# Row maxima of the short query tiles: a pass of ones on the shift matrices in place of spare rows of the low-key pass

## The chip, the cores and the metric

The kernel runs on one core of one Trainium2 chip. The metric is the device time of one execution in microseconds. The figure for the kernel before is the median of three runs. A profile is taken of one further execution; its span is the time from the first to the last recorded instruction.

## The reference, cut to what matters

The reference is one layer of a transformer with four parallel mixers and a feed-forward part, on 1024 tokens of width 1024 in float32. The change concerns the attention mixer. It has 8 heads of 64 dimensions in 2 groups of 4; a group shares its keys and values. For each query tile of 128 tokens three attentions are computed and summed with gates:

```
sc = q . kc * scale         # compressed keys, 63 of them
ss = q . ksel * scale       # selected blocks; here all blocks are selected, so all causal keys
sw = q . kw * scale         # a window of 512 keys
o  = gate0 * softmax(sc) vc + gate1 * softmax(ss) vs + gate2 * softmax(sw) vw
```

A softmax needs a shift per query row, so that the exponential doesn't overflow. The kernel takes the row's maximum.

## The kernel before, in words

**Order of the stages.** Projections of query, key and value come first, then attention (about 170 to 465 us), then the gates, the other mixers, the merge, the output projection and the feed-forward part. Every float32 product is made from a high and a low part in a 32-bit format for TensorE, so a product is two or three matmuls.

**Tasks and units.** A task is one query tile i of one group g with one of three branches: "slc" (all causal keys, i+1 key blocks of 128), "win" (at most 5 blocks) and "cmp" (the compressed keys, one block). There are 2 x 8 x 3 = 48 tasks. Group 0 takes its tiles from 7 down to 0 and group 1 from 0 up to 7, so the short tiles stand in the middle: 1, 0, 0, 1. A unit is one key block of a task; there are 148. Tile 0 has one unit in each branch, tile 1 has 2, 2 and 1.

**What a unit does.** TensorE computes the scores transposed, keys on partitions and 4 x 128 queries on columns, into PSUM bank 3 or 4 (function scores, lines 2747 to 2775): the high keys against the query tile, a mask in bfloat16 where the block needs one, and the low keys. The query tile holds the high half of the queries on partitions 0 to 63 and the low half on 64 to 127. ScalarE takes the exponential (line 1462) and copies its high part (1465), VectorE makes the low part (2055), and three units later TensorE multiplies with the values (lines 2796 to 2798). When a task is complete, ScalarE evacuates its output (1475), TensorE turns it (2903), VectorE gates it (2120 to 2127), GpSimd sums the three branches (1194), and TensorE turns the sum back (2914).

**Where the row's maximum comes from.** The same scores are first computed untransposed in pieces of up to 512 columns (function rows, 2687 and 2690), and VectorE reduces them to the negated maximum of each query (1954). GpSimd spreads the maxima over a diagonal, a shift matrix of 128 x (4 x 128) for each task (function make_shift, 1138); three of them exist at a time, and six sets of maxima. A matmul of ones on that matrix puts the shift of each query on every partition.

For cmp that matmul goes straight into the scores (2771). For slc and win it is done once for a task (row_product, 2781): it takes a turn of bank 3 or 4 of its own, two units ahead of the task (ROW_LEAD), and ScalarE copies 32 of its rows into the spare rows of a second query tile, q_row (shift_row, 1426). q_row has the high queries on partitions 0 to 63 (row_heads, 1421), the shifts of slc on 64 to 95 and those of win on 96 to 127. The low keys carry 1/32 in the rows 64 and up that belong to the branch. So the low-key pass on 96 or 128 rows adds the shift without a matmul of its own (2775).

**Order.** attention_slots writes the order out: slot u has unit u, the values of unit u-3, one or two pieces of a later task, and, where due, a row product, a copy of heads, shift matrices, a transpose of a complete task, a sum and a final transpose. Each engine runs through the slots in its own program, and semaphores count the steps: s_done the score units and row products of TensorE, exp_done the exponentials and row copies of ScalarE, shift_done the shift matrices. A turn of bank 3 or 4 waits until ScalarE has read the turn two before.

Of the kernel before, what the change touches and what calls it, by code (L numbers as in the profile page):

```python
# [15 lines left out]
P = 128  # L16
# [3 lines left out]
HD = 64  # L20
# [93 lines left out]
def after(eng, semaphore, base, n):  # L114


    if n > 0:
        eng.wait_ge(semaphore, base + n)
# [65 lines left out]
HIGH_LAST, HEADS_LAST = 7, 9  # L184
# [4 lines left out]
def attention_tasks():  # L189

    tasks = []
    for g in range(GROUPS):
        for i in TILE_ORDER[g]:
            first = max(0, i - WIN // P)
            tasks.append((i, "slc", 0, (i + 1) * P, i + 1, g))
            tasks.append((i, "win", first * P, (i + 1 - first) * P, i + 1 - first, g))
            tasks.append((i, "cmp", 0, CW, 1, g))
    return tasks


def attention_pieces(keys):

    pieces = []
    for c in range(0, keys, HALF):
        w = min(HALF, keys - c)
        heads = min(REP, HALF // w)
        heads = REP if heads == REP else 2 if heads >= 2 else 1
        pieces += [(r, heads, c, w) for r in range(0, REP, heads)]
    return pieces

LAG = 3
LEAD = 12
RING = 4

MAXIMA = 6
SHIFTS = 3
ROW_LEAD = 2


def attention_slots(tasks):


    units = [(n, j) for n, t in enumerate(tasks) for j in range(t[4])]
    first_cmp, second_slc = 2, 3
    order = list(range(first_cmp)) + [second_slc, first_cmp] + list(range(second_slc + 1, len(tasks)))
    pieces = [(n,) + p for n in order for p in attention_pieces(tasks[n][3])]
    first_unit = [units.index((n, 0)) for n in range(len(tasks))]
    last_unit = [first_unit[n] + tasks[n][4] - 1 for n in range(len(tasks))]  # L230
    slots, at = [], EARLY
    early = [(p,) + pieces[p] for p in range(EARLY)]
    turn_at = [last + LAG + 2 for last in last_unit]
    final_at = [min(turn_at[n] + 2, turn_at[n + 2] - 1) if n + 2 < len(tasks) else turn_at[n] + 2
                for n in range(2, len(tasks), 3)]
    final_at[0] = max(final_at[0], KEYS_1 + 2)
    for u in range(len(units) + LAG + 4):
        lead = LEAD + max(0, u - len(units) // 2) // 9
        slot = dict(n=u, pieces=[], unit=None, values=None, turn=None, sum=None, final=None, evacuate=None, row=None, heads=None, shifts=[])
        ahead = units[min(u, len(units) - 1)][0] + MAXIMA - 1  # L240
        while at < len(pieces) and pieces[at][0] <= ahead and (tasks[pieces[at][0]][1] != "cmp" or u > KEYS_0 + 2) and (
                first_unit[pieces[at][0]] <= u + ROW_LEAD + 2 or at <= u + lead and len(slot["pieces"]) < (1 if 0 < u <= KEYS_0 else 2)):
            slot["pieces"].append((at,) + pieces[at])
            at += 1
        if u < len(units):
            slot["unit"] = (u,) + units[u]
        if LAG <= u < len(units) + LAG:
            slot["values"] = (u - LAG,) + units[u - LAG]
        for n, first in enumerate(first_unit):
            if tasks[n][1] != "cmp" and n and max(first - ROW_LEAD, 0) == u:  # L250
                slot["row"] = n
            if n % 3 == 0 and n and u == (HEADS_LAST + 1 if n == 3 else first_unit[n - 3]):
                slot["heads"] = n // 3
        for n, last in enumerate(last_unit):
            if last + LAG == u:
                slot["evacuate"] = n
            if turn_at[n] == u:
                slot["turn"] = n
                slot["sum"] = n if n % 3 else None
            if n % 3 == 2 and final_at[n // 3] == u:  # L260
                slot["final"] = n // 3
        slots.append(slot)
    assert at == len(pieces)
    unit_at, row_at, at = {}, {0: 0}, 1
    ready = [0] * len(tasks)
    for slot in slots:
        for piece in slot["pieces"]:
            ready[piece[1]] = slot["n"]
    read = [first_unit[n] if t[1] == "cmp" else max(first_unit[n] - ROW_LEAD, 0) for n, t in enumerate(tasks)]
    for n in range(1, len(tasks)):  # L270
        ready[n] = max(ready[n], ready[n - 1], read[n - SHIFTS] if n >= SHIFTS else 0)
        slots[ready[n]]["shifts"].append(n)
    for slot in slots:
        if slot["unit"]:
            unit_at[slot["unit"][0]] = at
            at += 1
        if slot["row"] is not None:
            row_at[slot["row"]] = at
            at += 1
    return early, slots, last_unit, len(units), len(pieces), unit_at, row_at, at  # L280


def build(nc, x, norm1_g, w_in, conv_a_w, qk_norm_g, cmp_pe, cmp_w1, cmp_w2, pool_w, pool_scale,
          sgu_norm_g, sgu_w, sgu_b, w_branch, w_o, norm2_g, w_up, conv_ff_w, w_down, out):
    tasks = attention_tasks()
    early, slots, last_unit, UNITS, PIECES, unit_at, row_at, SCORES = attention_slots(tasks)
# [10 lines left out]
    with ExitStack() as ctx:  # L297
# [350 lines left out]
        def q_tile(g, t):  # L648
            return q_ring[t][:, :, :] if g else qT[:, :, t * P:(t + 1) * P]
# [10 lines left out]
        def cmp_mask(i, keys):  # L660
            at = (TT - 1 - i) * PER_TILE
            return cmask[:, at:at + keys]
# [422 lines left out]
        def _(pool):  # L1085
# [45 lines left out]
            def make_shift(n):  # L1131
                pool.wait_ge(max_done, piece_end[n])
                if tasks[n][3] > HALF:
                    pool.wait_ge(both_done, both_at[n] + 1)
                if n >= SHIFTS:
                    read = row_at[n - SHIFTS] if n % 3 < 2 else unit_at[last_unit[n - SHIFTS]]
                    pool.wait_ge(s_done, read + 1)
                nc.gpsimd.tensor_tensor(shift[:, n % SHIFTS, :, :], ident[:, :].unsqueeze(1).broadcast_to([P, REP, P]),
                                        nmx[:, n % MAXIMA, 0, :].unsqueeze(2).broadcast_to([P, REP, P]),
                                        ALU.mult).then_inc(shift_done, 1)  # L1140
# [33 lines left out]
            for slot in slots:  # L1174
# [12 lines left out]
                if slot["sum"] is not None:  # L1187
# [5 lines left out]
                    o, other = (o_gated[:, n % 4, :] for n in (3 * i, 3 * i + b))  # L1193
# [1417 lines left out]
        def _(pe):  # L2611
# [83 lines left out]
            for T in range(NTILES):  # L2695
                g, t = divmod(T, TT)
# [4 lines left out]
                for k in range(KT):  # L2701
# [19 lines left out]
                    first, last = k == 0, k == KT - 1  # L2721
# [24 lines left out]
            def scores(u, n, j):  # L2746

                i, kind, k0, keys, blocks, g = tasks[n]
                turn = unit_at[u]
                if j == 0 and kind == "cmp":  # L2750
                    pe.wait_ge(shift_done, n + 1)
                elif j == 0:
                    pe.wait_ge(exp_done, row_at[n] + 1)
                after(pe, exp_done, 0, turn - 1)
                q = q_tile(g, i)
                if kind == "cmp":
                    kh, kl, mask = kcAB[g][:, 0, :], kcAB[g][:, 1, :], cmp_mask(i, P)
                else:
                    at = k0 + j * P
                    kh, kl = (kAB[g][:, 2 * (kind == "win") + a, at:at + P] for a in range(2))  # L2760
                    mask = tri[:, :] if j == blocks - 1 else None
                    if kind == "win" and i >= WIN // P and j == 0:
                        mask = wstart[:, :]
                o = bank[:, 3 + turn % 2, :]
                nc.tensor.matmul(o, kh, q, start=True, stop=False)  # L2765
                if mask is not None:
                    nc.tensor.matmul(o, mask, identb[:, :].unsqueeze(1).broadcast_to([P, REP, P]), start=False,
                            stop=False)
                if kind == "cmp":
                    nc.tensor.matmul(o, kl, q, start=False, stop=False)  # L2770
                    nc.tensor.matmul(o, ones[:, :], shift[:, n % SHIFTS, :, :], start=False,
                                     stop=True).then_inc(s_done, 1)
                else:
                    used = 96 if kind == "slc" else P
                    nc.tensor.matmul(o, kl[0:used, :], q_row[n // 3 % 2][0:used, :, :], start=False, stop=True).then_inc(s_done, 1)  # L2775
# [92 lines left out]
            for slot in slots:  # L2868
                if slot["n"] == KEYS_0:
                    pe.wait_ge(keys_scaled, 4)  # L2870
                    compress_turn(0)
                if slot["n"] == LAG:
                    pe.wait_ge(evk_done, LAST)
# [17 lines left out]
                if slot["unit"]:  # L2891
                    scores(*slot["unit"])
# [4 lines left out]
                if slot["turn"] is not None:  # L2897

                    n = slot["turn"]
# [127 lines left out]
            for q in range(BK):  # L3027
# [9 lines left out]
                for t in MIXED[q]:  # L3037
# [6 lines left out]
                    for g4 in range(BK):  # L3044
                        o = bank[:, 4 + t % 4, g4 * P:(g4 + 1) * P]
# [59 lines left out]
            for step in range(STEPS):  # L3105
# [9 lines left out]
                for t in range(4):  # L3115
                    o, cols = bank[:, 4 * (m % 2) + t, :], slice(t * P, (t + 1) * P)
# [29 lines left out]
```

## Time and profile before

| | |
|---|---|
| median of three runs | 1942.8 us (1942.13 to 1942.84) |
| profiled execution | 1944.07 us, its span 1942.3 us |
| TensorE busy (its weight loads) | 1914.5 us, 99% (1563.5 us, 80%) |
| VectorE busy | 1219.4 us, 63% |
| ScalarE busy | 843.0 us, 43% |
| GpSimd busy | 475.8 us, 24% |
| units of tiles 1, 0, 0, 1 | about 306 to 337 us |

PE is TensorE's matmuls and PEld its weight loads; DVE is VectorE, ACT ScalarE, POOL GpSimd. A matmul's recorded time runs to its modelled end and overlaps the next, so its cost is read from the distance between starts. A weight load usually starts beside the matmul before its own.

### The profile page before, as it was taken

To read this page: it belongs to the slowest core of one execution; us is meant where nothing else is said; L and a number is where in the kernel's file an instruction comes from. 1 tells how busy PE (TensorE), PEld (TensorE's weight loads), DVE (VectorE), ACT (ScalarE), POOL (GpSimd) and SP (SyncE) were. 2 spreads that over 40 slices of the span, in tenths; PEclk is the share of its full clock that TensorE was granted. 3 is DMA by queue.
4 is the path that set the end of the run, shared out by engine and by line. 5 is a ranking of instruction groups with operands and counts; after the bars stand their busy time and mean duration, and the time that the engine had idled before them with its cause. 6 is when DMAs were issued, how large, how long until landed. Compare 5 with 4: busy or idle time off the path is not lost.

```text
span 1942.3 us, 24805 instructions
## 1 busy us (share of the span) xinstructions
PE 1914.5 (99%) x9095; PEld 1563.5 (80%) x9095; DVE 1219.4 (63%) x1995; ACT 843.0 (43%) x1468; POOL 475.8 (24%) x380
## 2 busy tenths in 40 slices
PE   7999999999999999999999999999999999999999
PEld 7997666667888888888888888887888888888887
DVE  6857788987633553334683536449665666667974
ACT  4535788886433333342122222334434343444442
POOL 2002234322222332220000000002543544425620
PEclk9999999999999999999999999999999999999999
DMA  6300000011333133336512313402332423357342
GB/s 173 64 1 1 1 1 1 1 44 33 116 106 115 44 87 109 108 109 222 167 51 69 100 44 120 151 3 85 125 109 87 125 89 106 101 205 249 107 141 87
DMA packets 176502, 177.68 MB, mean 91 GB/s; under 512 B 25900, under 2 KB 135678, under 8 KB 176382
## 3 DMA queue, kind: packets, MB, share of 16 engines
q1 hardware_dynamic: 174813, 175.71, 29.0%
q8 instruction: 73, 1.20, 0.3%
q10 hardware_dynamic: 1568, 0.39, 0.1%
q14 instruction: 48, 0.39, 0.1%
HBM read 132.82 MB, written 43.25 MB: 91 GB/s over the span
## 4 chain that ended last, share of the span: by engine, by line
PE 89%; DVE 7%; ACT 2%; issue 1%; DMA 1%; POOL 0%; SPq 0%; DVEq 0%; ACTq 0%
PE bank L2803 14%; PE bank L2804 14%; PE bank L2805 14%; PE bank L2947 4%; PE bank L2945 4%; PE bank L2946 4%; PE bank L3059 4%; PE bank L3118 4%; PE bank L3122 4%; PE bank L3120 4%; PE bank L2687 2%; PE bank L2765 2%; PE bank L2796 1%; PE bank L2798 1%; PE bank L2797 1%; PE bank L2775 1%
## 5 line engine op out<-in xcount | busy, mean ns | idle before, releaser
L2060 DVE TENSOR_TENSOR pair_l<-raw,pair_h 128x512 fp32r<-128x512 f32 x68 | 59.3, 873 | 109.5 <-ACT pair_h L1412 109.5
L2803 PE MATMUL bank<-t_h,block_h 128*128 128x512 f32 x320 | 124.9, 390 | 0.7 <-DVE block_l L2060 0.7
L2804 PE MATMUL bank<-t_l,block_h 128*128 128x512 f32 x320 | 124.5, 389 | 0.0
L2805 PE MATMUL bank<-t_h,block_l 128*128 128x512 f32 x320 | 124.5, 389 | 0.0
L2803 PE MATMUL bank<-d_h,pair_h 128*128 128x512 f32 x320 | 124.5, 389 | 0.0
L2804 PE MATMUL bank<-d_l,pair_h 128*128 128x512 f32 x320 | 124.5, 389 | 0.0
L2805 PE MATMUL bank<-d_h,pair_l 128*128 128x512 f32 x320 | 124.5, 389 | 0.0
L2060 DVE TENSOR_TENSOR block_l<-raw,block_h 128x512 fp32r<-128x512 f32 x68 | 66.8, 986 | 90.9 <-ACT block_h L1412 90.9
L3118 PE MATMUL bank<-right_h,left_h 128*128 128x512 f32 x308 | 119.9, 389 | 0.2 <-DVE right_l L2521 0.2
L3122 PE MATMUL bank<-right_h,left_l 128*128 128x512 f32 x308 | 119.8, 389 | 0.0
L3120 PE MATMUL bank<-right_l,left_h 128*128 128x512 f32 x308 | 119.8, 389 | 0.0
L2803 PE MATMUL bank<-actT_h,block_h 128*128 128x512 f32 x304 | 118.7, 391 | 0.3 <-DVE block_l L2060 0.3
L2803 PE MATMUL bank<-actT_h,pair_h 128*128 128x512 f32 x304 | 118.6, 390 | 0.0
L2804 PE MATMUL bank<-actT_l,pair_h 128*128 128x512 f32 x304 | 118.3, 389 | 0.0
L2805 PE MATMUL bank<-actT_h,block_l 128*128 128x512 f32 x304 | 118.3, 389 | 0.0
L2805 PE MATMUL bank<-actT_h,pair_l 128*128 128x512 f32 x304 | 118.3, 389 | 0.0
L2804 PE MATMUL bank<-actT_l,block_h 128*128 128x512 f32 x304 | 118.3, 389 | 0.0
L2055 DVE TENSOR_TENSOR pT_l<-pT,pT_h 128x512 fp32r<-128x512 f32 x148 | 115.0, 778 | 4.4 <-ACT pT_h L1465 4.1
L1216 POOL TENSOR_TENSOR side<-raw,side 128x512 f32<-128x512 f32 x40 | 52.0, 1300 | 244.4 <-DVE pair_l L2060 149.1
L1954 DVE TENSOR_REDUCE nmx<-bank 128x1 f32<-128x512 f32 (+4 forms) x154 | 97.0, 635 | 19.0 <-PE bank L2690 17.8
L1462 ACT ACTIVATE pT<-bank 128x512 f32<-128x512 f32 x148 | 87.8, 593 | 40.3 <-PE bank L2775 29.4
L1412 ACT ACTIVATE pair_h<-side 128x512 fp32r<-128x512 f32 x80 | 50.4, 630 | 115.3 <-PE bank L2805 115.3
(418 smaller groups left out, 5235.4 us busy)
## 6 DMA issues: line engine op xcount, KB each, us to landing
raw<-in_w_in SPq DMA_DIRECT2D x60, 512.0 KB, 4.8
raw<-in_w_up SPq DMA_DIRECT2D x44, 512.0 KB, 5.2
left_raw<-spilled SPq DMA_DIRECT2D x77, 256.0 KB, 2.7
gates_kept<-kept SPq DMA_DIRECT2D x32, 512.0 KB, 2.6
spilled<-spill_s SPq DMA_DIRECT2D x44, 256.0 KB, 2.0
sig_all<-gates_kept SPq DMA_DIRECT2D x20, 512.0 KB, 3.3
raw<-in_w_branch SPq DMA_DIRECT2D x16, 512.0 KB, 4.0
block<-in_w_down SPq DMA_DIRECT2D x6, 1024.0 KB, 7.1
```

What stands on the lines that cost most here:

```text
L1462: nc.scalar.activation(pT[:, u % RING, :], bank[:, 3 + at % 2, :], ACT.Exp).then_inc(exp_done, 1)
L1954: nc.vector.tensor_reduce(nmx[:, n % MAXIMA, c // HALF, r0:r0 + heads], bank[:, 7 if at < EARLY else at % 2, 0:heads * w].rearrange("p (r ...
L2055: nc.vector.tensor_tensor(pT_l[:, u % RING, :], pT[:, u % RING, :], pT_h[:, u % RING, :].bitcast(F32), ALU.subtract).then_inc(ptl_done, 1)
L2060: nc.vector.tensor_tensor(operand_l(n), pair_source(n), operand_h(n).bitcast(F32), ALU.subtract).then_inc(pair_low, 1)
L2803: nc.tensor.matmul(out, wh, b[0][:, kt, :], start=start and kt == 0, stop=False, skip_group_check=seeded)
L2804: nc.tensor.matmul(out, wh, b[1][:, kt, :], start=False, stop=False, skip_group_check=seeded)
L2805: ins = nc.tensor.matmul(out, wl, b[0][:, kt, :], start=False, stop=stop and kt == 3, skip_group_check=seeded)
L2945: nc.tensor.matmul(o, wh(k), ah(k)[:, cols], start=k == 0, stop=False)
L2946: nc.tensor.matmul(o, wh(k), al(k)[:, cols], start=False, stop=False)
L3118: nc.tensor.matmul(o, left_h[:, slot, cols], right_h[:, slot, :], start=p == 0 and not chained, stop=False, skip_group_check=chained)
L3120: nc.tensor.matmul(o, left_h[:, slot, cols], right_l[:, slot, :], start=False, stop=False, skip_group_check=chained)
L3122: ins = nc.tensor.matmul(o, left_l[:, slot, cols], right_h[:, slot, :], start=False, stop=p == MID - 1, skip_group_check=chained)
```

## The change

A task is now direct if it is cmp, as before, or if its query tile is 0 or 1. The units of direct tasks take the shift by a matmul of ones on the shift matrix inside each unit. Their low-key pass runs on the query tile itself; for slc and win on partitions 0 to 63 alone, for cmp on all 128. The row products and row copies of these tasks and the copies of heads of these tiles are no longer issued. A shift matrix is held until the last unit of its task has read it, where it was held until the row product.

```
+SHORT = 2
+def direct(task):
+    return task[1] == "cmp" or task[0] < SHORT
...
-            if tasks[n][1] != "cmp" and n and max(first - ROW_LEAD, 0) == u:
+            if not direct(tasks[n]) and n and max(first - ROW_LEAD, 0) == u:
                 slot["row"] = n
-            if n % 3 == 0 and n and u == (HEADS_LAST + 1 if n == 3 else first_unit[n - 3]):
+            if n % 3 == 0 and n and not direct(tasks[n]) and u == (HEADS_LAST + 1 if n == 3 else first_unit[n - 3]):
                 slot["heads"] = n // 3
...
-    read = [first_unit[n] if t[1] == "cmp" else max(first_unit[n] - ROW_LEAD, 0) for n, t in enumerate(tasks)]
+    read = [last_unit[n] if direct(t) else max(first_unit[n] - ROW_LEAD, 0) for n, t in enumerate(tasks)]
...
-                    read = row_at[n - SHIFTS] if n % 3 < 2 else unit_at[last_unit[n - SHIFTS]]
+                    read = unit_at[last_unit[n - SHIFTS]] if direct(tasks[n - SHIFTS]) else row_at[n - SHIFTS]
                     pool.wait_ge(s_done, read + 1)
...
-                if j == 0 and kind == "cmp":
+                if j == 0 and direct(tasks[n]):
                     pe.wait_ge(shift_done, n + 1)
...
-                if kind == "cmp":
-                    nc.tensor.matmul(o, kl, q, start=False, stop=False)
+                if direct(tasks[n]):
+                    used = P if kind == "cmp" else HD
+                    nc.tensor.matmul(o, kl[0:used, :], q[0:used, :, :], start=False, stop=False)
                     nc.tensor.matmul(o, ones[:, :], shift[:, n % SHIFTS, :, :], start=False,
                                      stop=True).then_inc(s_done, 1)
```

Over the whole kernel that is 8 row products, 8 row copies and 4 copies of heads less, and 12 matmuls of ones more; 12 low-key passes run on 64 rows where they ran on 96 or 128.

## Rows read from the trace of the kernel before

**Rows 1.** The page: busy us (share of the span) and instructions.
```profile
PE 1914.5 (99%) x9095; PEld 1563.5 (80%) x9095; DVE 1219.4 (63%) x1995; ACT 843.0 (43%) x1468; POOL 475.8 (24%) x380
```

**Rows 2.** Busy us by window: PE, PEld, DVE, ACT, POOL; clock, DMA share, GB/s.
```profile
300.00:320.00 20.00, 20.00 (x121) 14.50 (x120) 14.02 (x33) 18.07 (x32) 10.25 (x10) 1.00 0.00 1
320.00:345.00 25.00, 23.96 (x136) 15.75 (x135) 23.70 (x54) 21.60 (x40) 13.21 (x13) 1.00 0.00 1
345.00:370.00 25.00, 24.72 (x136) 16.65 (x135) 21.98 (x50) 21.69 (x40) 8.53 (x8) 1.00 0.00 1
```

**Rows 3.** By line: row products, row copies, shift matrices; ns min/median/max, first and last start.
```profile
L2781 PE MATMUL bank<-shift,ones x32: 388/393/475, 172.5 to 446.2; 128*128 128x512 f32 x32
...
L1426 ACT ACTIVATE q_row<-bank x32: 588/590/593, 173.1 to 447.0; 32x512 fp32r<-32x512 f32 x32
...
L1138 POOL TENSOR_TENSOR shift<-ident,nmx x48: 1036/1369/1491, 171.3 to 439.3; 128x512 fp32r<-128x512 f32 x48
```

**Rows 4.** Order of time, TensorE, a unit without mask: start us, us.
```profile
359.34 0.39 PE L2765 MATMUL bank<-q_tile,kAB 128*128 128x512 f32 x1
359.57 0.39 PE L2775 MATMUL bank<-q_row,kAB 96*128 96x512 f32 x1
359.80 0.39 PE L2796 MATMUL bank<-pT_h,vc_h 128*65 128x512 f32 x1
...
361.18 0.40 PE L2765 MATMUL bank<-q_tile,kAB 128*128 128x512 f32 x1
```

**Rows 5.** Order of time, around the transposes of 63 compressed keys.
```profile
232.25 0.39 PE L2798 MATMUL bank<-pT_h,v_l 128*65 128x512 f32 x1
...
232.57 0.20 PEld L2659 LDWEIGHTS bank<-ident,ckd 63*128 63x128 f32 x2 [0.41 <-issue]
...
232.83 0.63 PE L2687 MATMUL bank<-kcAB,qT 128*128 128x64 f32 x4
```

**Rows 6.** Order of time, around a matmul with 63 weight columns.
```profile
213.58 0.40 PE L2798 MATMUL bank<-pT_h,v_l 128*65 128x512 f32 x1
...
213.81 0.41 PE L2903 MATMUL bank<-ident,oT 65*128 65x65 f32 x4
...
214.15 0.43 PE L2654 MATMUL bank<-w,h 128*63 128x128 f32 x2
...
214.52 0.50 PE L2687 MATMUL bank<-kAB,qT 128*128 128x512 f32 x1
...
214.85 0.39 PE L2765 MATMUL bank<-qT,kAB 128*128 128x512 f32 x1
```

**Rows 7.** Order of time, TensorE's waits from 330 to 352 us.
```profile
330.48 0.40 PE L2781 MATMUL bank<-shift,ones 128*128 128x512 f32 x1
331.05 0.43 PE L2903 MATMUL bank<-ident,oT 65*128 65x65 f32 x4 [0.18 <-DVE o_gated L2127]
331.30 0.42 PE L2687 MATMUL bank<-kAB,q_tile 128*128 128x384 f32 x1
...
334.74 0.40 PE L2798 MATMUL bank<-pT_h,vc_l 128*65 128x512 f32 x1
335.55 0.43 PE L2903 MATMUL bank<-ident,oT 65*128 65x65 f32 x4 [0.41 <-DVE o_gated L2127]
336.27 0.44 PE L2914 MATMUL bank<-ident,o_gated 128*128 128x128 f32 x2 [0.28 <-POOL o_gated L1194]
...
350.59 0.40 PE L2798 MATMUL bank<-pT_h,v_l 128*65 128x512 f32 x1
351.27 0.44 PE L2903 MATMUL bank<-ident,oT 65*128 65x65 f32 x4 [0.28 <-DVE o_gated L2127]
```

**Rows 8.** Order of time: a sum, two shift matrices and VectorE's low part beside them.
```profile
327.88 0.74 POOL L1194 TENSOR_TENSOR o_gated<-o_gated 128x256 f32<-128x256 f32 x1 [1.53 <-DVE o_gated L2127]
328.58 2.49 POOL L1138 TENSOR_TENSOR shift<-ident,nmx 128x512 fp32r<-128x512 f32 x2
...
328.65 1.52 DVE L2055 TENSOR_TENSOR pT_l<-pT,pT_h 128x512 fp32r<-128x512 f32 x1
```

## The prediction

> **What bounds the kernel now.** I read the page's list of busy times first. The reader is to see that TensorE is the bound nearly everywhere: 99% of the span busy [rows 1]. The change touches only the attention stage, and in it the stretch in which the units of query tiles 1, 0, 0, 1 run, one after the other, from 306 to 337 us. So the second view is the busy time by window [rows 2]. From 300 to 320 us TensorE has no idle time at all; from 320 to 345 it is idle for 1.04 us of 25, VectorE is at 23.70 of 25 and ScalarE at 21.60; from 345 to 370 TensorE is idle for 0.28. No view gives the loss directly: it is read in the order of time, from the distance between starts, because a matmul's recorded end overlaps the next one. At full pace one 512-column matmul starts 0.23 us after the one before [rows 4]. Measured so, TensorE loses 0.34 us at 331.05, 0.58 at 335.55, 0.47 at 336.27 (0.72, where four such transposes take 0.25 at 331.05) and 0.45 at 351.27: together 1.84 us, nearly all behind VectorE's or GpSimd's gated outputs [rows 7]. That sum is the most that a lighter path can give back.
>
> **The change part by part.** The sum stands against the profiled execution's own time, 1944.07 us (span 1942.3); the runs' median is 1942.8, 1.27 lower, and I carry the difference over to it unchanged.
>
> *Matmuls counted.* Eight row products go (two tasks of each of four tiles), each one start of 0.23 us [rows 3, 4]: −1.84 us. Twelve units (1+1 and 2+2 key blocks in each of two groups) get a matmul of ones on the shift matrices: 12 × 0.23 = +2.76. Net +0.92 us of TensorE work, in a stretch that is bound by it.
>
> *The low-key pass on 64 rows.* Its duration does not change with the rows: with 96 rows it starts 0.23 us after its forerunner and its follower 0.23 after it, as with 128 [rows 4]. But going from 128 to 64 rows may cost something by itself, and that decides this case. No matmul of before has 64 contraction rows. The nearest has 63: the transposes of the compressed keys. There the weight load begins only 0.32 us after the matmul before it started, not beside it, though what it needs is long there: 0.09 us lost [rows 5]. A 65-row transpose behind the same kind of matmul starts after 0.23 (213.58 to 213.81), so nothing is lost at 65 rows [rows 6]. Weights 63 columns wide do the same as 63 rows: 213.81 to 214.15 is 0.34 for transposes that take 0.25, and on the way back the 512-column matmul at 214.52 has its follower at 214.85, 0.33 later where 0.23 is normal, because its weights were not loaded beforehand: another 0.10 [rows 6]. So one switch costs about 0.19 us with 512-column neighbours, half as wait for the array to run empty, half as a weight load that nothing covers. A direct unit has two switches: into the 64-row pass and out of it to the ones, 0.38 us. In units with a causal mask the mask matmul is the neighbour on the way in; I price it the same. Bounds: 0 if 64 rows count as the whole array; 0.26 by the 63-row pair taken alone (232.25 to the 64-column matmuls at 232.83 is 0.58, where 0.23 and two transposes at a quarter of 0.25 each make 0.36, and some 0.04 of uncovered load behind it); 0.45 if the mask's neighbour costs a little more. I take 0.38, since its neighbours are of the size that the change has: 12 × 0.38 = +4.6 us (0 to 5.4).
>
> On whether 64 belongs with 63 or with 65 the Trainium skill, "TensorEngine Tiling (Array Packing)", Tiling Modes, says that a contraction of up to 64 rows is a tiling of its own and that going from one tiling to another drains TensorE; by it the sum is the +5.5 below. The Trainium skill's "TensorE: Matmul & The Clock Gate", Why this matters for your kernels, says that a single matmul on few rows takes the same time as one on 128; read alone, that gives +0.92, which is rival A. The 63-row rows agree with the first; no run here shows 64.
>
> Together TensorE's own stream grows by 0.92 + 4.6 = 5.5 us.
>
> *ScalarE.* Eight row copies of 0.59 us go [rows 3], and four copies of heads, which I price alike: 7.1 us, none of it bounding TensorE. It makes ScalarE's part of a unit earlier, and each score unit now waits for the exponential two units back with no row product between. This helps to remove the waits above; it cannot give more than these 1.84 us.
>
> *GpSimd.* The same 48 shift matrices are made, 1.37 us each [rows 3]. Those of the short tiles come one by one, each after the last unit of the task three back, where they came in threes. The wait that is added stands at the head of GpSimd's queue; behind it are the sums of the gated branches, for which TensorE's final transposes wait. A unit lasts at least 1.84 us (359.34 to 361.18) [rows 4]; with one unit per task, three units are 5.5 us, and one shift matrix with one sum ahead is about 1.37 + 0.74 [rows 3, 8]: it is late by nothing, with 3 us to spare. The sum for the final transposes of tile 1 goes behind one shift matrix and may be late by some tenths. Taken as 0 (0 to +0.5).
>
> *VectorE* gets no work more or less. Its low parts are slower while GpSimd runs: 1.52 us for one beside two shift matrices [rows 8], and two more shift matrices fall behind 317 us than before. A few tenths either way.
>
> *What of it is hidden.* By 320 us six of the twelve units have run and five of the eight row products are gone, so TensorE is 6 × 0.61 − 5 × 0.23 = 2.5 us later (0.61 is 0.38 and a matmul of 0.23); nothing idle was there to take it up. From 320 to 337 it gets 6 × 0.61 − 3 × 0.23 = 3.0 us more, against waits of 1.39. VectorE, which bound that part, has these 3.0 us more for the same work, so the waits should go, and most of the one at 351. I take 1.9 for this with the smaller gaps that I did not list (0 to 2.4). Sum: 5.5 − 1.9 = +3.6 us, so 1947.7 for the profiled execution and **1946.4 us** as a median.
>
> **The rivals.** A, *no switch at 64 rows* (not slower): the array counts 64 as it counts 96. Then only +0.92 is added, ScalarE's relief and the slack of 1.84 work on it, and the waits shrink by about 1.4: −0.5, 1942.3. For it: 96 and 65 rows cost nothing. Against it: 63 do, and 64 is half the array, the same side as 63. It decides below some 0.08 us a unit, where the twelve pairs no longer outweigh what the waits give back.
>
> B, *nothing is hidden*: the waits come from the order on VectorE and stay, since its inputs come later by as much as TensorE does. Then the whole 5.5 stands: 1948.3. For it: VectorE is at 23.7 of 25 [rows 2]. Against it: its work is fixed and TensorE's grows.
>
> C, *the late shift matrix*: GpSimd's chain (last unit, shift matrix, sum, next shift matrix) is the pace of one-unit tasks. Six tasks that wait one sum, 0.74 us each [rows 8], add 4.4 to the 3.6: 1950.8. Against it: 3 us to spare in each.
>
> **How the numbers follow.** What a measurement here can tell from no change is about 0.2%, 3.9 us: 1938.9 to 1946.7. Forecast 0.62, its own range 1945.0 to 1947.6; A 0.15; B 0.18; C 0.05. Slower: four tenths of the forecast (0.24), nearly all of B (0.17) and C (0.04) make 0.45. Same: the rest of the forecast (0.38), most of A (0.13) and a little of B: 0.53. Faster 0.02. The range of 8 in 10 reaches from inside A to the upper half of B: 1942.7 to 1948.6.
>
> **What would show it.** In the order of time the weight load of the 64-row pass starts 0.3 us after the matmul before it instead of beside it, and the same at the ones behind it; a direct unit without a mask takes 0.38 + 0.23 us longer. If the loads stay beside the matmuls, A holds. The waits at 331, 335 and 336 us are gone; if they stand, B. A wait of the ones on the shift matrix would be C. The forecast is wrong if the time from 300 to 345 us grows by under 2 or over 6 us, or if the difference arises outside of it.

## The result and the profile after

The changed kernel takes 1946.66 us (median of 12 runs, 1945.73 to 1948.21) against 1942.79 of before in the same job: a ratio of 1.0020, 95% interval 1.0012 to 1.0027, or +3.87 us. The forecast was 1946.4. The profiled execution took 1946.44 us, its span 1944.6.

The page's busy times and then the window from 320 to 345 us, as in [rows 1, 2]: us of PE, PEld, DVE, ACT, POOL, then clock, DMA share and GB/s.

```profile
PE 1917.0 (99%) x9099; PEld 1561.8 (80%) x9099; DVE 1218.5 (63%) x1995; ACT 835.8 (43%) x1456; POOL 475.1 (24%) x380
```

```profile
320.00:345.00 25.00, 25.00 (x139) 16.15 (x138) 20.87 (x53) 17.98 (x34) 12.86 (x13) 1.00 0.00 1
```

TensorE has four matmuls more, as counted, and ScalarE is 7.2 us lighter. From 320 to 345 us TensorE has no idle time left, VectorE has come down from 23.70 to 20.87 and ScalarE from 21.60 to 17.98. VectorE has the same 1995 instructions, but they fall into a longer stretch: the bound engine does more per unit.

Two profiled executions may differ before the change is reached (here by 1.4 us, before the first task is turned). So I compare a stretch between two marks that both kernels have: from the turning of task 14 to that of task 28, which holds all twelve units (in before they run from 304.46 to 337.5 us, a little wider than the 306 to 337 named ahead). First before, then after, in the order of time.

```profile
299.67 0.41 PE L2903 MATMUL bank<-ident,oT 65*128 65x65 f32 x4
...
348.99 0.41 PE L2903 MATMUL bank<-ident,oT 65*128 65x65 f32 x4
```

```profile
298.26 0.41 PE L2910 MATMUL bank<-ident,oT 65*128 65x65 f32 x4
...
351.40 0.41 PE L2910 MATMUL bank<-ident,oT 65*128 65x65 f32 x4
```

The stretch grows from 49.32 to 53.14 us, by 3.82. From there to the last turned task both take 121.1 us, and so the whole difference is in this stretch.

What happens in it shows in two direct units of after, one without and one with a mask (start us, us; PEld is the weight load).

```profile
302.82 0.48 PE L2771 MATMUL bank<-qT,kAB 128*128 128x512 f32 x1
303.23 0.18 PEld L2777 LDWEIGHTS bank<-qT,kAB 64*128 64x128 f32 x1 [0.25 <-issue]
303.23 0.50 PE L2777 MATMUL bank<-qT,kAB 64*128 64x512 f32 x1
303.65 0.19 PEld L2778 LDWEIGHTS bank<-shift,ones 128*128 128x128 f32 x1 [0.24 <-issue]
303.66 0.50 PE L2778 MATMUL bank<-shift,ones 128*128 128x512 f32 x1
303.76 0.14 PEld L2803 LDWEIGHTS bank<-pT_h,v_h 128*65 128x65 f32 x1
303.99 0.40 PE L2803 MATMUL bank<-pT_h,v_h 128*65 128x512 f32 x1
...
305.23 0.39 PE L2773 MATMUL bank<-identb,tri 128*128 128x512 bf16 x1
...
305.55 0.50 PE L2777 MATMUL bank<-qT,kAB 64*128 64x512 f32 x1
...
305.98 0.50 PE L2778 MATMUL bank<-shift,ones 128*128 128x512 f32 x1
...
306.32 0.40 PE L2803 MATMUL bank<-pT_h,v_h 128*65 128x512 f32 x1
```

The loads for the 64-row pass and for the ones start with their own matmul; only the load for the values stands beside the matmul before it again. From the 64-row pass to the ones is 0.43 us and from the ones on 0.33, where 0.23 each is the pace of [rows 4]. The way in adds 0.09 (0.41 us from the high-key pass to the 64-row pass, where 0.32 is normal for a pass that stands behind a mask in bfloat16). Together 0.20 + 0.10 + 0.09 = 0.39 to 0.40 us a unit, the price of two switches.

The waits of [rows 7], in after:

```profile
332.66 0.40 PE L2805 MATMUL bank<-pT_h,v_l 128*65 128x512 f32 x1
332.89 0.41 PE L2910 MATMUL bank<-ident,oT 65*128 65x65 f32 x4
...
337.65 0.39 PE L2805 MATMUL bank<-pT_h,vc_l 128*65 128x512 f32 x1
337.89 0.41 PE L2910 MATMUL bank<-ident,oT 65*128 65x65 f32 x4
338.13 0.39 PE L2921 MATMUL bank<-ident,o_gated 128*128 128x128 f32 x2
...
353.01 0.40 PE L2805 MATMUL bank<-pT_h,v_l 128*65 128x512 f32 x1
353.68 0.43 PE L2910 MATMUL bank<-ident,oT 65*128 65x65 f32 x4 [0.27 <-DVE o_gated L2133]
```

The first three are gone: 0.23, 0.24 and 0.24 us between starts. The one that stood at 351.27 stands at 353.68, as long as it was (0.67 between starts).

### The profile page after: what moved, and what is told of

Its sections match the earlier page's. It is cut to its first block, busy times and chain, and to the rows that moved or that the text cites. A ratio compares the mean times of both kernels' runs of the same rounds, so it can differ in the third digit from the quotient of the medians.

```text
span 1944.6 us, 24793 instructions
## 1 busy us (share of the span) xinstructions
PE 1917.0 (99%) x9099; PEld 1561.8 (80%) x9099; DVE 1218.5 (63%) x1995; ACT 835.8 (43%) x1456; POOL 475.1 (24%) x380
## 4 chain that ended last, share of the span: by engine, by line
PE 90%; DVE 6%; ACT 1%; issue 1%; SPq 1%; POOL 0%; DMA 0%; DVEq 0%; ACTq 0%
PE bank L2810 14%; PE bank L2811 14%; PE bank L2812 14%; PE bank L2952 4%; PE bank L2954 4%; PE bank L2953 4%; PE bank L3066 4%; PE bank L3125 4%; PE bank L3129 4%; PE bank L3127 4%; PE bank L2693 2%; PE bank L2771 2%; PE bank L2803 1%; PE bank L2804 1%; PE bank L2805 1%; PE bank L2782 1%
```

## The experiments

Theory: each direct unit pays two switches between a pass on 128 rows and one on 64. Rivals: the added matmuls and the later shift matrices cost the time; or a pass on few rows is slow by itself. In all runs the time of before is that of the same job.

**All rows instead of 64.**

```
-                    used = P if kind == "cmp" else HD
+                    used = P
```

> The changed kernel, but its 12 direct slc and win units run the low-key pass on all 128 rows instead of 64. Rows 64 and up of the low keys hold one value for all keys of a branch, so each query's scores move by a constant, which the softmax drops. Theory (the 64-row pass costs two switches of the array, 0.40 us a unit in the trace of after): 12 x 0.40 = 4.8 us of matmul time go, 0.92 us for four more matmuls stay, and the waits that the longer units had hidden (1.9 us) come back in part: 1942.0 to 1943.4. Rival 1 (the 3.9 us come from the added matmuls and the later shift matrices): within 0.5 us of after, 1946.2 to 1947.2. Rival 2 (a 64-row pass is only slow because its weights are loaded late, and any pass between mask and ones would be): 1945 or more.

Measured: 1942.9 us against 1942.89 (ratio 0.9999, 0.9990 to 1.0008). The whole 3.9 us is gone, though every added matmul and every later shift matrix is still there. Both rivals fall: added and moved work is not the cause, and a pass between mask and ones is not slow as such. In the order of time the loads stand beside the matmuls before them again; the last lines are two waits and the end of the stretch:

```profile
298.55 0.41 PE L2910 MATMUL bank<-ident,oT 65*128 65x65 f32 x4
...
303.11 0.48 PE L2771 MATMUL bank<-qT,kAB 128*128 128x512 f32 x1
303.19 0.19 PEld L2777 LDWEIGHTS bank<-qT,kAB 128*128 128x128 f32 x1
303.42 0.39 PE L2777 MATMUL bank<-qT,kAB 128*128 128x512 f32 x1
303.42 0.19 PEld L2778 LDWEIGHTS bank<-shift,ones 128*128 128x128 f32 x1
303.65 0.40 PE L2778 MATMUL bank<-shift,ones 128*128 128x512 f32 x1
...
333.58 0.40 PE L2805 MATMUL bank<-pT_h,vc_l 128*65 128x512 f32 x1
334.11 0.43 PE L2910 MATMUL bank<-ident,oT 65*128 65x65 f32 x4
334.83 0.44 PE L2921 MATMUL bank<-ident,o_gated 128*128 128x128 f32 x2 [0.28 <-POOL o_gated L1200]
...
347.78 0.41 PE L2910 MATMUL bank<-ident,oT 65*128 65x65 f32 x4
```

Task 14 was turned at 298.55 here, so the stretch is 49.23 us, 0.09 under before: the four added matmuls (0.92 us) are hidden, as rival A of the prediction had it for an array without a switch, though it expected 0.4 us more to be hidden. The waits before the transposes at 335.55 and 336.27 in before are still here, 0.30 and 0.47 us by the starts.

**One row more than 64.**

```
-                    used = P if kind == "cmp" else HD
+                    used = P if kind == "cmp" else HD + 1
```

> The changed kernel, but the 12 direct slc and win units run the low-key pass on 65 rows instead of 64: one row more. Theory (a step between 64 and 65, by which half of the array or the whole is used): as the one with all 128 rows, within 0.5 us, 1942.0 to 1943.4; its weight loads stand beside the matmul before them. Rival 2 (a partly filled pass between other passes is slow as such): as after, 1946.2 to 1947.2.

Measured: 1942.77 us against 1942.89 (1.0001, 0.9992 to 1.0010). At 65 rows the same unit reads:

```profile
303.54 0.48 PE L2771 MATMUL bank<-qT,kAB 128*128 128x512 f32 x1
303.63 0.19 PEld L2777 LDWEIGHTS bank<-qT,kAB 65*128 65x128 f32 x1
303.86 0.40 PE L2777 MATMUL bank<-qT,kAB 65*128 65x512 f32 x1
303.86 0.19 PEld L2778 LDWEIGHTS bank<-shift,ones 128*128 128x128 f32 x1
304.10 0.40 PE L2778 MATMUL bank<-shift,ones 128*128 128x512 f32 x1
```

One row decides: 0.24 us from the pass to the ones where it was 0.43. The Trainium skill, "TensorEngine Tiling (Array Packing)", Tiling Modes, lists 64 rows as a tiling of its own, apart from the one of 128, and says that changing the tiling mode drains TensorE. The late loads of the 64-row runs agree with it (0.43 us to the next start), and 65 rows run as 128 do.

**The switch alone, in the kernel before.**

```
                 if kind == "cmp":
-                    nc.tensor.matmul(o, kl, q, start=False, stop=False)
+                    nc.tensor.matmul(o, kl[0:HD, :], q[0:HD, :, :], start=False, stop=False)
```

> The kernel before, with one edit: the low-key pass of its 16 cmp units runs on 64 rows instead of 128; the product of the low keys with the low queries is left out. No matmul, shift matrix or row product is added, removed or moved. Theory: 16 x 0.40 = 6.4 us more of TensorE, of which 0.5 to 2 us disappear in the waits of 331 to 336 us: 1947.2 to 1948.7. Rival 1 (added matmuls and later shift matrices): 1942.8, within 0.5.

Measured: 1947.83 us against 1942.89 (1.0025, 1.0015 to 1.0035), +4.9 us with no matmul more. One of the units, late in the stage:

```profile
437.95 0.39 PE L2767 MATMUL bank<-identb,cmask 128*128 128x512 bf16 x1
...
438.27 0.50 PE L2770 MATMUL bank<-q_tile,kcAB 64*128 64x512 f32 x1
...
438.69 0.50 PE L2771 MATMUL bank<-shift,ones 128*128 128x512 f32 x1
```

From mask to ones is 0.74 us, where the mask and a pass of 128 rows take 0.46 (339.50 to 339.96 in before). Against before each task's turning falls behind by 0.37 to 0.42 us with each such unit, except between 320 and 346 us, where the waits take 1.2 us up: 16 × 0.39 − 1.2 = 5.0.

**Price of a switch or of a pass.** The same 64-row passes, each cut into two matmuls:

```
-                    nc.tensor.matmul(o, kl[0:HD, :], q[0:HD, :, :], start=False, stop=False)
+                    for r in (0, 2):
+                        nc.tensor.matmul(o[:, r * P:(r + 2) * P], kl[0:HD, :], q[0:HD, r:r + 2, :], start=False,
+                                         stop=False)
```

> The kernel before with the low-key pass of its 16 cmp units on 64 rows, as in the earlier run, but each pass cut into two matmuls of 256 columns, so there are 32 of the 64-row matmuls and still 16 ways into them and 16 out. Theory (the price is for going between 128 and 64 rows): as with one matmul of 512 columns, some 0.0 to 0.1 us a unit more, 1947.5 to 1949.5, and the second matmul's weights load beside the first. Rival (the price is for each 64-row matmul): 16 x 0.4 = 6.4 us more, less what is hidden, 1953 to 1954.5.

Measured: 1947.91 us against 1942.58 (1.0028, 1.0017 to 1.0039).

```profile
437.32 0.39 PE L2767 MATMUL bank<-identb,cmask 128*128 128x512 bf16 x1
437.63 0.29 PEld L2771 LDWEIGHTS bank<-q_tile,kcAB 64*128 64x128 f32 x2 [0.23 <-issue]
437.64 0.50 PE L2771 MATMUL bank<-q_tile,kcAB 64*128 64x256 f32 x2
438.06 0.50 PE L2773 MATMUL bank<-shift,ones 128*128 128x512 f32 x1
```

Both halves together take 0.42 us, as the one matmul did. The price is for going in and out, not for a matmul.

**Tile 0 alone, on all rows.**

```
-SHORT = 2
+SHORT = 1
...
-                    used = P if kind == "cmp" else HD
+                    used = P
```

> Direct tasks are those of tile 0 alone (SHORT = 1), with the low-key pass on all 128 rows. Four row products and four row copies go and four matmuls of ones come, so TensorE's count is that of before. Theory: with no switch and no more matmuls only the lighter ScalarE is left, which takes up to 1.4 us of the waits at 331 to 336 us: 1941.4 to 1942.8. Rival 3 (those waits belong to VectorE's order and don't yield to ScalarE): 1942.8, within 0.3.

Measured: 1941.7 us against 1942.89 (0.9994, 0.9985 to 1.0003), and once more:

> Tile 0 direct on full rows once more, as the yardstick for the two others on the same chip and to see whether it is faster than before beyond doubt: 1941.3 to 1942.3, about 1 us under before.

Measured: 1942.22 us against 1942.87 (0.9995, 0.9987 to 1.0004). The medians lie 1.2 and 0.7 us under before, but neither interval excludes no change; "beyond doubt" was not reached. The stretch itself is shorter in both profiles, 48.35 us in each against 49.32. Of the three waits the first is gone, the second is shorter, and the third still stands:

```profile
298.16 0.41 PE L2910 MATMUL bank<-ident,oT 65*128 65x65 f32 x4
...
333.10 0.43 PE L2910 MATMUL bank<-ident,oT 65*128 65x65 f32 x4 [0.20 <-DVE o_gated L2133]
333.81 0.44 PE L2921 MATMUL bank<-ident,o_gated 128*128 128x128 f32 x2 [0.28 <-POOL o_gated L1200]
...
346.51 0.41 PE L2910 MATMUL bank<-ident,oT 65*128 65x65 f32 x4
```

**ScalarE's work put back into it.** On the kernel of the last experiment; nothing reads what the copies write:

```
+            if direct(tasks[n]) and tasks[n][1] != "cmp" and max(first - ROW_LEAD, 0) == u:
+                slot["copy"] = n
-            if n % 3 == 0 and n and not direct(tasks[n]) and u == (HEADS_LAST + 1 if n == 3 else first_unit[n - 3]):
+            if n % 3 == 0 and n and u == (HEADS_LAST + 1 if n == 3 else first_unit[n - 3]):
...
+                if slot["copy"] is not None:
+                    n, p0 = slot["copy"], HD + 32 * (slot["copy"] % 3)
+                    nc.scalar.activation(q_row[n // 3 % 2][p0:p0 + 32, :, :],
+                                         pT[p0:p0 + 32, slot["unit"][0] % RING, :].rearrange("p (r n) -> p r n", r=REP),
+                                         ACT.Copy)
```

> Tile 0 direct on full rows, as in the run before, but ScalarE does again the work that this had saved it: the two copies of heads, and four copies of 32 rows in the slots where the row copies stood; nothing reads them. TensorE, VectorE and GpSimd do what they did. Theory A (the 1.0 us that tile 0 direct gained in the attention stage was the lighter ScalarE): about the kernel before again, 1942.4 to 1943.1. Theory B (it was the order of the turns: no row product between two score units, so scores wait for ScalarE less closely): 1941.4 to 1942.1, as without the copies.

Measured: 1943.44 us against 1942.87 (1.0000, 0.9991 to 1.0009), above both ranges by the median, and nearer to theory A's. The stretch of the profile tells more:

```profile
299.64 0.41 PE L2917 MATMUL bank<-ident,oT 65*128 65x65 f32 x4
...
321.47 0.63 PE L2700 MATMUL bank<-kcAB,q_tile 128*128 128x64 f32 x4 [0.42 <-DVE nmx L1967]
...
335.27 0.43 PE L2917 MATMUL bank<-ident,oT 65*128 65x65 f32 x4 [0.20 <-DVE o_gated L2140]
335.99 0.44 PE L2928 MATMUL bank<-ident,o_gated 128*128 128x128 f32 x2 [0.28 <-POOL o_gated L1202]
...
348.72 0.41 PE L2917 MATMUL bank<-ident,oT 65*128 65x65 f32 x4
```

49.08 us: of the 0.97 that tile 0 gained, 0.73 went back with ScalarE's copies, but not where it was gained. It stands in one place, at 321.47, where TensorE now waits for a row maximum (about 0.7 us with the slower piece behind it; in before 0.2). The waits from 330 us on stay as they were without the copies: the first is gone, and the two others show 0.20 and 0.28 us of idle time in both profiles. So this run shows that ScalarE's work can cost this kernel 0.7 us. It does not show that the lighter ScalarE took the waits of 331 to 336 us away, as theory A had it, and what did so in this kernel is not settled.

**Tile 0 alone, with the 64-row pass.**

```
-SHORT = 2
+SHORT = 1
```

> The changed kernel with SHORT = 1: tile 0 alone is direct, with the 64-row pass, so four units switch the array. Theory (0.40 us a switch pair, less what waits hide): 4 x 0.40 = 1.6 us over the full-row form of it, less up to 1.0 hidden: 1942.3 to 1943.4. Rival (the switch costs only where many follow each other): as the full-row form, 1941.7.

Measured: 1943.54 us against 1942.87 (1.0003, 0.9994 to 1.0012), 0.1 us above the expected range.

```profile
298.38 0.41 PE L2910 MATMUL bank<-ident,oT 65*128 65x65 f32 x4
...
348.32 0.41 PE L2910 MATMUL bank<-ident,oT 65*128 65x65 f32 x4
```

49.94 us, 1.59 over the full-row form of the same kernel, or four times 0.40; the medians of the two in one job lie 1.3 us apart (1943.54 and 1942.22). That some of it would be hidden was wrong: the four units are done before 326.1 us, and the two waits that the full-row form has left stand behind them, at 334.91 and 335.62 us here, as long as there (0.37 and 0.46 by the starts). The rival of switches that cost only where many follow each other falls.

## Why the prediction was right

*Count of matmuls.* +0.92 us of starts: four matmuls more in the page, and 0.23 us for each where no switch stands beside it (the run on all rows).

*The switch at 64 rows.* This was the open step, read from rows with 63 rows and 63 columns [rows 5, 6] and put at 0.38 us a unit. It is 0.39 to 0.40: a pass on 65 or 128 rows costs none of it, and 4, 12 and 16 units pay it alike. From the high keys to the values the twelve units are 4.7 us longer than in the run on all rows; with the 0.92 that makes 5.6, where 5.5 was forecast. Masked units pay what the others do, as assumed. The 0.38 was made by doubling what was read of one switch. [rows 6] hold a whole pair, and the part between, which was not read, bears the doubling out: from 214.15 to 214.52 is 0.37 us for two matmuls of 128 columns, which take 0.14 elsewhere (318.58 to 318.72), so the pair there lost 0.09 + 0.23 + 0.10 = 0.42.

*What is hidden.* 5.6 − 3.8 = 1.8 us, where 1.9 was forecast, but not wholly from where it was said to come. The three waits at 331, 335 and 336 us went (1.39). The wait at 351 did not: it arises behind the stretch, on VectorE, and came along unchanged. In its place came gaps that the prediction did not list: in before 0.2 at 321.48 (half of it in the slower piece behind the gap) and 0.1 at 333.19; what is left is under 0.1. The prediction called 1.84 the most that could come back and then took 1.9 with gaps that it did not list; that the sum was met is in part luck, since the 1.84 held 0.45 for the wait at 351.

The reason given was also too narrow. It named VectorE's added time first and ScalarE as a help. The waits at 335.55 and 336.27 needed the longer units to go wholly: with all rows and the same lighter ScalarE 0.30 and 0.47 us of them stand, and with the 64-row passes nothing. The wait at 331.05 did not need them, nor the lighter ScalarE: it is gone too with tile 0 alone and ScalarE's work put back, where TensorE got no longer. What the prediction put at a few tenths either way was larger, and it helped: VectorE's low parts. In [rows 8] a shift matrix began at 328.58, just ahead of the low part at 328.65, which took 1.52 us. In after the same pair stands the other way round:

```profile
329.92 0.68 DVE L2061 TENSOR_TENSOR pT_l<-pT,pT_h 128x512 fp32r<-128x512 f32 x1
329.94 1.56 POOL L1144 TENSOR_TENSOR shift<-ident,nmx 128x512 fp32r<-128x512 f32 x1
```

Three low parts of before that began while shift matrices were being made, at 321.94, 323.60 and 328.65, took 1.41, 1.19 and 1.52 us. The same three take 0.94, 0.68 and 0.68 in after, where the shift matrices come one at a time, and 0.68 each with tile 0 alone and ScalarE's work put back. In after that is 1.8 us less of VectorE's time ahead of the waits. Whether this or the order of TensorE's turns removed the wait at 331.05, no run shows.

*GpSimd.* Put at 0, and it is: no matmul of after waits for a shift matrix between 300 and 345 us, and GpSimd waits for TensorE instead:

```profile
POOL shift L1144 <- PE bank L2778: 13.8, 8, 3.7
```

(us in total, times, longest.) Eight shift matrices had to wait for the last unit of an older task, up to 3.7 us, and none became late by it. Rival C needed them late. Rival B needed the waits of 331 to 336 us to stand, and they went. Rival A needed 64 rows to count as the whole array; it describes the kernel with 65 rows.

The median moved by 3.87 us, just under the 0.2% that was named as the bound, in the case with the larger chance (0.53). That bound was too wide: the interval of the ratio, 1.0012 to 1.0027, lies wholly above 1, so with twelve runs of each a change of this size can be told from none.

## What to carry to other kernels

Where a TensorE stream is the bound, count the changes between matmuls on 64 rows and on more, not only the matmuls: here each pair cost 0.39 to 0.40 us, 1.7 times a matmul of 512 columns, and what the change saved could not pay for twelve. If rows above 64 can be filled with something harmless, such as a term that the softmax drops, try the longer contraction: here it was the cheaper one. To find such places, look for weight loads that start together with their own matmul instead of with the one before, and then at the distance between starts. The load alone is not enough: those of the bfloat16 masks start so too (432.43 in before), and a mask costs a unit no more than its own matmul (0.78 us from the high keys to the values at 331.60, 0.55 without a mask at 329.24).

## What was not expected of the hardware

The step is as sharp as one row: 64 rows cost 0.43 us to the next start and 65 cost 0.24. The other surprise is on VectorE. A low part that began 0.07 us behind a shift matrix of GpSimd took 1.52 us (328.65 in before); one that began 0.02 us ahead of it took 0.68, and then the shift matrix took 1.56, where others took 1.04 (321.99 in after). In these two pairs the one that started second took longer.
